# Two own-row projections in the attention loop, and whole low parts on VectorE

## The edit

The projections o and g_a leave the own pieces. Their weights become 16 pieces of 128 x 1024 in `w_split`: heads 1 to 4 of the loop each take four of them, which are half a projection (512 columns), and the result is added to the bias that was loaded ahead. In the stage behind the loop, each low part is one VectorE instruction of 2048 columns (one single piece, the first of the last gate, is GpSimd's). There is a further buffer with a slot for own pieces, the first own pieces are loaded earlier, the embedding product comes ahead of the branches, and branch A comes before branch B.

```diff
+CHUNKS = 4
+CHUNK_HEAD = 1
+for _h in range(H_B):
+    B_K.append(N_SPLIT)
+    B_Q.append(N_SPLIT + 1)
+    N_SPLIT += 2
+    if CHUNK_HEAD <= _h < CHUNK_HEAD + CHUNKS:
+        B_CH.append(N_SPLIT)
+        N_SPLIT += 4
 O_VA = 0
-O_O = O_VA + 4
-O_GA = O_O + 4
-O_GB = O_GA + 4
-O_BR = O_GB + 4
+O_GB = O_VA + 4
+O_PLE = O_GB + 4
+O_BR = O_PLE + 1
...
+        EXTRA = buf("extra", 4096)
...
-        SO, SGA, SGB = XB[:, 5120:6144], MASK, G2[:, 15360:16384]
+        SO, SGA, SGB = XB[:, 5120:6144], EXTRA[:, 0:1024], EXTRA[:, 1024:2048]
...
-        LO_DVE, LO_POOL = slice(0, 1344), slice(1344, OPC)
...
-        def own_lo(eng, ops, c, name, ns):
+        def own_lo(eng, ops, name, ns):
             for n in ns:
-                eng.wait_ge(sem("own_hi"), n - O_O + 1)
-                hi, lo = parts[(n - O_O) % len(parts)]
-                ops.tensor_tensor(lo[:, c], OWN_SLOTS[slot_of(n)][:, c], hi[:, c], ALU.subtract).then_inc(sem(name), 1)
+                eng.wait_ge(sem("own_hi"), n - O_GB + 1)
+                hi, lo = parts[(n - O_GB) % len(parts)]
+                ops.tensor_tensor(lo, OWN_SLOTS[slot_of(n)], hi, ALU.subtract).then_inc(sem(name), 1)
...
+        def chunk_tensor(pe, c):
+            pe.wait_ge(sem("k_evac"), c + CHUNK_HEAD + 1)
+            for s in range(4):
+                pe.wait_ge(w_split, B_CH[c] + s + 1)
+                wh, wl = (w.rearrange("p (k n) -> p k n", k=2) for w in seg_of(B_CH[c] + s))
+                for k in range(2):
+                    last = three(PS[4], XH[:, 2 * s + k, OWN_T], XL[:, 2 * s + k, OWN_T], wh[:, k, :], wl[:, k, :],
+                                 s == 0 and k == 0, s == 3 and k == 1)
+                last.then_inc(sem("chunk_used"), 1)
+
+        def chunk_vector(dve, c):
+            t = GATES[c // 2][0][:, HALVES[c % 2]]
+            dve.wait_ge(sem("chunk_used"), 4 * c + 4)
+            dve.wait_ge(sem("b_own_in"), 48)
+            nc.vector.tensor_tensor(t, PS[4], t, ALU.add).then_inc(sem("chunk_evac"), 1)
...
 def _(pool):
             for h in range(H_B):
-                if h + 2 < H_B:
-                    lo_mix(pool, B_KQ + 2 * h + 4)
-                    lo_mix(pool, B_KQ + 2 * h + 5)
+                for n in after_keys(h) + after_chunk(h):
+                    lo_mix(pool, n)
                 if h == H_B - 2:
                     own_x_pool(pool)
-                if h == H_B - 1:
-                    own_lo_pool(pool, range(O_O, DVE_ALONE))
                 suffix_pool(pool, h)
-            own_lo_pool(pool, range(DVE_ALONE + 1, N_OWN))
+            own_lo(pool, nc.gpsimd, "own_lo_pool", [POOL_ALONE])
...
 def _(pe):
                 if h >= 1:
                     tri_tensor(pe, h - 1)
+                if CHUNK_HEAD <= h < CHUNK_HEAD + CHUNKS:
+                    chunk_tensor(pe, h - CHUNK_HEAD)
                 z_tensor(pe, h)
+            av_tensor(pe, H_B - 2)
             pe.wait_ge(sem("k_evac"), H_B)
-            own_rows(pe, O_O, L0, PS[4:6])
-            av_tensor(pe, H_B - 2)
-            pe.wait_ge(sem("at_z"), H_B)
-            own_rows(pe, O_GA, L0, PS[2:4])
+            rows_piece(pe, O_GB, 0, L0, PS[4:6])
+            rows_piece(pe, O_GB + 1, 2, L0, PS[4:6])
+            ya_turn_tensor(pe)
+            rows_piece(pe, O_GB + 2, 4, L0, PS[4:6])
+            rows_piece(pe, O_GB + 3, 6, L0, PS[4:6], True)
             tri_tensor(pe, H_B - 1)
-            pe.wait_ge(sem("gate_evac"), 1)
-            own_rows(pe, O_GB, L0, PS[4:6])
             av_tensor(pe, H_B - 1)
+            ple_tensor(pe)
             branches_tensor(pe)
...
 def _(act):
                 k_scalar(act, h)
                 qb_scalar(act, h)
-                if h + 2 < H_B:
-                    hi_mix(act, B_KQ + 2 * h + 4)
-                    hi_mix(act, B_KQ + 2 * h + 5)
+                for n in after_keys(h):
+                    hi_mix(act, n)
...
+                if h >= 2:
+                    y_scalar(act, h - 2)
                 if h >= 1:
                     w_scalar(act, h - 1)
-                if h >= 2:
-                    y_scalar(act, h - 2)
+                for n in after_chunk(h):
+                    hi_mix(act, n)
...
                 softplus_scalar(act, h)
```

More of the change, by code:

```diff
@@ L216, in seg_of, with after_keys, after_chunk @@
             return fseg[(n - B_V0) % 4]
+        def after_keys(h):
+            return [n for n in (B_K[h] + 4, B_Q[h] + 4) if n < N_SPLIT]
+        def after_chunk(h):
+            c = h - CHUNK_HEAD
+            return [B_CH[c] + 4 + s for s in range(4)] if 0 <= c < CHUNKS else []
         def used(n):
+            if n in B_K:
+                return sem("k_done"), 2 * B_K.index(n) + 2
+            if n in B_Q:
+                return sem("qb_done"), B_Q.index(n) + 1
             if n >= B_KQ:
-                h, q = divmod(n - B_KQ, 2)
-                return (sem("qb_done"), h + 1) if q else (sem("k_done"), 2 * h + 2)
+                c = sum(n >= b for b in B_CH) - 1
+                return sem("chunk_used"), 4 * c + n - B_CH[c] + 1
             if n in B_KA:
@@ L253, in build @@
         OWN_SLOTS = [G2[:, 0:OPC], G2[:, OPC:2 * OPC], RAW[:, :], RING[:, 12288:12288 + OPC], RING[:, 14336:14336 + OPC],
-                     G2[:, 9216:9216 + OPC], G2[:, 6144:6144 + OPC]]
-        parts = [(t[:, 2 * OPC * i:2 * OPC * i + OPC], t[:, 2 * OPC * i + OPC:2 * OPC * i + 2 * OPC])
-                 for t, i in [(XR, 0), (XR, 1), (XR, 2), (SEG, 0), (SEG, 1)]]
-        LO_DVE, LO_POOL = slice(0, 1344), slice(1344, OPC)
-        DVE_ALONE = O_O + 4
+                     G2[:, 9216:9216 + OPC], G2[:, 6144:6144 + OPC], EXTRA[:, 2048:2048 + OPC]]
+        parts = [(SEG[:, OPC:2 * OPC], SEG[:, 2 * OPC:3 * OPC])]
+        parts += [(XR[:, 2 * OPC * i:2 * OPC * i + OPC], XR[:, 2 * OPC * i + OPC:2 * OPC * i + 2 * OPC]) for i in range(3)]
+        parts += [(SEG[:, 3 * OPC:4 * OPC], SEG[:, 0:OPC])]
         POOL_ALONE = O_PG
+        SLOTS_FIRST = [0, 1, 7, 6, 2, 3, 4]
+        SLOTS_TURN = [0, 1, 7, 2, 3, 4, 5]
         def slot_of(n):
-            if n < O_O:
+            if n < O_GB:
                 return (5, 0, 1, 5)[n]
[L270 to L274, removed]
+            m = n - O_GB
+            return SLOTS_FIRST[m] if m < len(SLOTS_FIRST) else SLOTS_TURN[(m - len(SLOTS_FIRST)) % len(SLOTS_TURN)]
         def before(n):
@@ L280, in wait_lo @@
         def wait_lo(eng, n):
-            eng.wait_ge(sem("own_lo_dve"), n - O_O + (1 if n < POOL_ALONE else 0))
-            eng.wait_ge(sem("own_lo_pool"), n - O_O + (1 if n < DVE_ALONE else 0))
+            if n == POOL_ALONE:
+                eng.wait_ge(sem("own_lo_pool"), 1)
+            else:
+                eng.wait_ge(sem("own_lo_dve"), n - O_GB + (0 if n > POOL_ALONE else 1))
         def load_own(sp, n):
             last = before(n)[-1:]
-            if last and last[0] >= O_O:
+            if last and last[0] >= O_GB:
                 wait_lo(sp, last[0])
@@ L298, in load_own @@
                 sp.wait_ge(sem("av_done"), 4)
-            elif n == O_O + 3:
+            elif slot_of(n) == 2:
                 sp.wait_ge(w_split, N_SPLIT)
-            else:
+            elif slot_of(n) in (3, 4):
                 sp.wait_ge(sem("qb_done"), H_B)
                 sp.wait_ge(sem("xto"), 2)
-            if n == O_O + 21:
+            if slot_of(n) == 5 and n >= O_GB:
                 sp.wait_ge(sem("av_done"), H_B)
-            sp.dma_start(OWN_SLOTS[slot_of(n)], w_own_in[n]).then_inc(sem(f"own_in{slot_of(n)}"), 16)
+            sp.dma_start(OWN_SLOTS[slot_of(n)], w_own_in[n]).then_inc(sem(f"x_or_slot_in{slot_of(n)}"), 16)
@@ L311, in own_hi @@
         def own_hi(act, ns):
             for n in ns:
-                act.wait_ge(sem(f"own_in{slot_of(n)}"), 16 * len(before(n)) + 16)
-                if n - len(parts) >= O_O:
+                act.wait_ge(sem(f"x_or_slot_in{slot_of(n)}"), 16 * len(before(n)) + 32)
+                if n - len(parts) >= O_GB:
                     act.wait_ge(sem("own_used"), n - len(parts) + 1)
-                elif n == O_O:
+                elif n == O_GB:
+                    act.wait_ge(sem("qb_done"), H_B - 1)
+                elif n == O_GB + 1:
@@ L346, in own_piece @@
             wait_lo(pe, n)
-            return [w.rearrange("p (k n) -> p k n", k=k) for w in parts[(n - O_O) % len(parts)]]
+            return [w.rearrange("p (k n) -> p k n", k=k) for w in parts[(n - O_GB) % len(parts)]]
         def chunk(banks, left, c, right, k, start, stop, first=0):
@@ L1097, in k_tensor @@
         def k_tensor(pe, h):
-            pe.wait_ge(w_split, B_KQ + 2 * h + 1)
+            pe.wait_ge(w_split, B_K[h] + 1)
             if h:
                 pe.wait_ge(sem("k_evac"), h)
+                if h > CHUNK_HEAD:
+                    pe.wait_ge(sem("chunk_evac"), min(h - CHUNK_HEAD, CHUNKS))
             else:
@@ L1338, in turn, with gate_vector, ya_turn_tensor, ple_tensor @@
             return last
-        GATES = [(SO, O_O), (SGA, O_GA), (SGB, O_GB)]
```

(114 more changed lines are left out.)

104 lines of the change are left out of this document (39 added, 65 removed).

## The program it belongs to

```python
x = layer_norm(ALPHA * x + 0.5 * swiglu(x, ffn_wg[0], ffn_wu[0], ffn_wd[0]), ...)   # hidden 2816
proj = x @ w_in + b_in        # q, k, v, o of mixer A; q, k, v of mixer B; gates g_a, g_b
y_a = head_norm(mlstm_chunkwise(q_a, k_a, v_a, i_a, log_f)) * sigmoid(o_a)           # 4 heads
y_b = stick_breaking_attention(q_b, k_b, v_b)                                        # 8 heads of 128
merged = sigmoid(g_a) * (y_a @ w_branch_a) + sigmoid(g_b) * (y_b @ w_branch_b)
x = layer_norm(ALPHA * x + merged @ w_mix_out, ...)
x = layer_norm(ALPHA * x + 0.5 * swiglu(x, second set of weights), ...)
x = layer_norm(ALPHA * x + sigmoid(x @ w_ple_gate + b) * (p @ w_ple), ...)
```

## Baseline

| what | value |
|---|---|
| median of 3 runs | 1370.24 us (1367.36 to 1388.35) |
| profiled execution, span of the slowest core | 1367.7 us |
| spans of the eight cores | 1360.3 to 1367.7 us |
| PE busy | 1303.8 us (95%) |
| DVE, ACT, POOL busy | 622.0, 451.0, 470.7 us |
| chain that ended last | PE 74%, DVE 18%, DMA 2% |
| L213, POOL low parts of 128 x 1024 | 76 of 2464 ns |

### Profiler output for the unedited kernel

How to read it: one execution, slowest core, us unless ns; L and a number is a source line. 1 busy time by engine, 2 the same in 40 slices (tenths; PEclk the granted TensorE clock), 3 DMA queues, 4 the chain that set the end, 5 groups by cost and what they waited for, 6 DMA issues and landing times.

```text
span 1367.7 us, 14323 instructions; the slowest of 8 cores (1360.3 to 1367.7 us)
## 1 busy us (share of the span) xinstructions
PE 1303.8 (95%) x6045; PEld 1079.4 (79%) x6045; DVE 622.0 (45%) x664; ACT 451.0 (33%) x489; POOL 470.7 (34%) x253
## 2 busy tenths in 40 slices
PE   7999999999999999999998998899999999989985
PEld 5788888888888888888887887888878886667864
DVE  3222222313131313131348539951244348989987
ACT  4321111111121212121214244510155657747653
POOL 3131221212121304040404324401254437858973
PEclk9999999999999999999999999999999999989998
DMA  8520111112110102020202111105212328897991
GB/s 238 162 93 30 63 34 59 49 44 62 31 63 31 62 31 82 12 92 0 93 0 62 49 63 64 45 0 154 86 64 73 102 82 263 294 318 253 346 341 75
DMA packets 29764, 139.11 MB, mean 102 GB/s; under 512 B 3830, under 2 KB 4214, under 8 KB 21124
## 3 DMA queue, kind: packets, MB, share of 16 engines
q1 hardware_dynamic: 28372, 132.34, 29.2%
q10 hardware_dynamic: 1328, 5.85, 1.5%
HBM read 137.61 MB, written 0.52 MB: 101 GB/s over the span
## 4 chain that ended last, share of the span: by engine, by line
PE 74%; DVE 18%; issue 2%; DMA 2%; ACT 2%; POOL 1%; ACTq 1%; SPq 0%; DVEq 0%
PE banks L360 21%; PE banks L361 21%; PE banks L362 21%; DVE x_transposed L328 5%; DVE segments L328 3%; PE banks L967 2%; DVE mixer L793 2%; PE banks L354 2%; PE banks L1163 1%; PE banks L975 1%; DMA raw<-in_w_split 1%; PE banks L356 1%; PE banks L1264 1%; DMA mixer<-in_w_own 1%; PE banks L672 1%
## 5 line engine op out<-in xcount | busy, mean ns | idle before, releaser
L213 POOL TENSOR_TENSOR segments<-raw,segments 128x1024 fp32r<-128x1024 f32 x76 | 186.4, 2464 | 603.6 <-ACT segments L208 603.5
L360 PE MATMUL banks<-x_transposed,segments 128*128 128x512 f32 (+1 forms) x928 | 361.0, 389 | 15.4 <-DVE x_transposed L408 9.1
L361 PE MATMUL banks<-x_transposed,segments 128*128 128x512 f32 (+1 forms) x928 | 359.7, 388 | 0.0
L362 PE MATMUL banks<-x_transposed,segments 128*128 128x512 f32 (+1 forms) x928 | 359.4, 387 | 0.0
L360 PEld LDWEIGHTS banks<-x_transposed,segments 128*128 128x128 f32 x928 | 175.7, 189 | 51.4 <-issue 12.3
L516 DVE TENSOR_TENSOR ffn_work<-ffn_work,banks 128x512 f32<-128x512 f32 x44 | 30.3, 688 | 390.0 <-ACT ffn_work L435 390.0
L362 PEld LDWEIGHTS banks<-x_transposed,segments 128*128 128x128 f32 x928 | 175.7, 189 | 35.6
L361 PEld LDWEIGHTS banks<-x_transposed,segments 128*128 128x128 f32 x928 | 175.7, 189 | 35.1
L528 DVE SCALAR_TENSOR_TENSOR x_and_later<-banks,x_and_later 128x512 f32<-128x512 f32 x176 | 120.3, 689 | 92.9 <-PE banks L362 91.7
L435 ACT ACTIVATE ffn_work<-banks 128x512 f32<-128x512 f32 x44 | 26.3, 598 | 368.1 <-PE banks L362 368.1
L360 PE MATMUL banks<-ffn_segments,ffn_hidden 128*128 128x512 f32 x352 | 137.8, 392 | 0.0
(11 more groups left out here) (237 smaller groups left out, 1768.7 us busy)
## 6 DMA issues: line engine op xcount, KB each, us to landing
raw<-in_w_split SPq DMA_DIRECT2D x99, 512.0 KB, 3.6
mixer<-in_w_own SPq DMA_DIRECT2D x34, 1024.0 KB, 9.6
own_weights<-in_w_own SPq DMA_DIRECT2D x21, 1024.0 KB, 8.4
raw<-in_w_own SPq DMA_DIRECT2D x11, 1024.0 KB, 7.8
x_and_later<-in_x_t SPq DMA_DIRECT2D x8, 512.0 KB, 7.9
x_and_later<-in_x_nat ACTq DMA_DIRECT2D x1, 4096.0 KB, 18.7
mixer<-in_b_vb SPq DMA_DIRECT2D x2, 512.0 KB, 5.2
x_and_later<-in_ln_g SPq DMA_DIRECT2D x2, 512.0 KB, 13.8
```

The source lines that it names most:

```text
L213: nc.gpsimd.tensor_tensor(lo, raw[n % 2], hi, ALU.subtract).then_inc(w_split, 1)
L360: nc.tensor.matmul(ps, lh, rh, start=start, stop=False)
L361: nc.tensor.matmul(ps, lh, rl, start=False, stop=False)
L362: return nc.tensor.matmul(ps, ll, rh, start=False, stop=stop)
```

## A guess before measuring

TensorE was taken to set the pace up to the last z of attention, the own-row stream after it. Minus 33, minus 3, plus 22 and plus 6 summed to minus 8 us: 1361 us, range 1343 to 1378.

## On the chip

Slower: a run takes 1.8% more time than it did.

The changed kernel took 1.0183 times the time of the kernel before, with a 95% interval of 1.0154 to 1.0212: it is slower; whether by more than 2% the interval leaves open. Its four runs took 1383.2, 1384.8, 1401.5 and 1402.8 us; in the last two a pair of neighbouring cores showed a clock of 0.96 where the others had about 0.98, and what follows leaves such runs out, so it explains some 14 to 16.5 us of the difference (1384.0 less 1370.2 and 1367.5, the medians of two series of the kernel before). The profiled run took 1384.75 us.

What follows compares the result with a forecast made beforehand.

Steps and rivals of the forecast that it cites:

- The price of the matmuls: Attention loop: four heads each gain 24 x 0.2275 = 5.5 us on TensorE, which sets their pace; plus 22 us.
- The low parts: Behind the loop: whole low parts on VectorE should take 2.24 us, so the split stops setting the end.
- The stretch up to the first layer norm: Behind the loop: 17 weight pieces in place of 25, so 66 us in place of 98.64; minus 33 us.
- the remainder: Second FFN: TensorE is already near its floor there, so only minus 3 us.
- A saving of 36 us behind the loop: After the last z: the saving up to the first layer norm and in the second FFN together, minus 36 us.
- the allowance for feeding: Four attention heads: four more GpSimd low parts each, with loads and casts queued behind, cost 1 to 2 us a head; plus 6.
- The other side: Attention loop: six splits a head, in series with two raw buffers, delay the triangle product 9 us a head; 1392 us.
- a stretch bound by VectorE: After the last z: a weight piece costs TensorE 2.73 us, but VectorE's 1344 columns take 3.07 us beside GpSimd.

## Looking back

### Why the prediction was wrong

The forecast was 1361 us, a gain of 8; the kernel became slower, by a ratio of 1.0183 (1.0154 to 1.0212); the traces explain some 14 to 16.5 us of that. (The forecast's own terms, minus 8 from 1370.2, give 1362.)

**The main cause.** The moved projections cost the attention loop far more than they save behind it, because to the 22 us of their matmuls came some 32 of waiting, most of it for weights that were not there in time. Over the eight cores the median from the first to the last z (the scores of a head) rose from 128.0 to 183.0 us, plus 55.0, while the stretch from the last z to the end fell from 235.7 to 193.9, minus 41.8: together plus 13.2, as the median span of the cores did (1363.0 to 1376.2). When the low parts alone became whole VectorE instructions, the kernel took 1356.0 us, 0.85% faster than before; so the rest of the change, the move with the loads and the order that go with it, costs 28 us. With the moved matmuls kept but their weights neither loaded nor split, the kernel took 1365.6 and 1368.2 us.

**What was right.** The price of the matmuls: 24 in each of four heads were to add 5.5 us a head, and with those matmuls fed from resident data, heads 2 to 4 (of 0 to 7, each from the z before to its own) took 23.5 us each against 18.06 before. The low parts: 2.24 us were estimated for 2048 columns on VectorE, 2.29 were measured. The stretch up to the first layer norm was to shrink by 33 us and shrank by 30.6; the remainder was to give 3 and gave about 10 on the two profiled cores, of which the whole low parts alone gave 4 to 5; where the rest comes from was not isolated. A saving of 36 us behind the loop was forecast, 41.8 came, so 5.8 us of the miss in the loop do not show in the time.

**The step that failed** was the allowance for feeding: "I allow 1 to 2 us a head: plus 6". Of the 55.0 us that the loop grew by, the forecast had 28: these 6, and 22 of matmuls. The step adds the busy times of GpSimd (17.6 us of a head of 23.5) and takes the rest for slack. But the pieces pass a load, a cast and a low part in turn, two raw buffers let the next load start only after the low part two pieces back, and the softplus of the head stands in ScalarE's order behind the casts. The changed kernel's ScalarE sat 45.8 us of the loop before casts whose load was missing, and TensorE 20.5 us before the triangle product (0.0 and 1.7 us in the kernel before). Measured in place of the 6 us were some 32:

- Heads 1 to 4: 18.9 us beyond the matmuls, which vanish when nothing is fed. Own loads (the 1 MB pieces for the stage behind the loop) moved from between the raw loads took 6.2 us of them off, and two more raw buffers another 6.9. The remaining 5.8 us no run undid; the traces of that last kernel put them on VectorE behind GpSimd's low parts: every one of heads 2 to 4 on the eight cores that lasted 26.0 us or more had a clamp (VectorE's first step after z) of 4.9 to 5.2 us in place of 0.69, and none of the others had one above 2.8.
- Heads 5 and 6: 7.6 us, which the forecast did not have at all. The last raw loads stood in the queue behind a wait and a 1 MB load. With both moved, and the other own loads too, the two heads lost 3.3 us of this, and head 6 was back at 18 us. The rest lies in head 5, which took 18.0 us when nothing was fed; by which way the feed holds it stays open.
- Head 7: 5.3 us, not foreseen either. On ScalarE two sigmoids and an own cast stand ahead of the eviction of the keys; on VectorE an own low part of 2.29 us and four products of together 1.67 stand ahead of the queries, which the z waited for to the end; and the z then ran at a granted clock of 0.50, 1.2 GHz, in 3.75 us in place of 1.78. This is read from the trace; no run undid it. Whole low parts alone, without the move, make this head 1.1 us longer (19.4 to 20.5).

**The other side was named, but given too little weight.** The prediction's way to 1392 us had splits in series with two raw buffers and ahead of the softplus, at 9 us a head. It was 12.4, 3.7 and 4.0 us in heads 2, 3 and 4, none in head 1, and 13 in the three heads behind them. The order on ScalarE was not the whole of it: with half of the casts put behind the softplus, the loop was still 179.3 us, since GpSimd's low parts then met VectorE's subtractions (3.40 and 3.16 us in place of 1.23 and 1.01).

**And the move had little to win.** With no feed at all the kernel took 1365.6 and 1368.2 us, about as long as before, and more than the 1356.0 of the low parts alone. Once whole low parts let TensorE all but set the pace behind the loop, a matmul costs there nearly what it costs in the loop: against that kernel the unfed one saved 26.2 us behind the loop (220.8 to 194.6) and paid 35.7 in it (129.1 to 164.8). Of these 35.7, 23.3 lie in heads 1 to 4, where the matmuls were added, so with heads 5 to 7 mended as well the move would win some 3 us (an estimate, 26.2 less 23.3). The prediction credited the move with shortening a stretch bound by VectorE; the low parts alone already bring 14.9 us behind the loop.

**What stays open:** how much of the last 5.8 us in heads 1 to 4 is the wait behind GpSimd itself and how much the slower clock after it, what holds head 5 with two raw buffers, how head 7 divides between ScalarE's and VectorE's order, and what all the mended orders and buffers together would give. None of it was tried.

### What to carry to other kernels

Work that is moved into a loop which TensorE sets costs its full price there (23.5 us a head in place of 18.06), so it gains only what the old place wasted; first measure what the old place is worth once its own bottleneck is gone. When the moved work needs weights, add up the round of load, cast and low part with the number of buffers, and look at what each engine's order puts behind it, not at busy shares: GpSimd was busy for 91 of 186 us of the loop and yet its low parts lay on the chain. In an ordered queue, a wait or a large transfer ahead of a small urgent load is paid by whoever waits for that load (9.48 us for 512 KB behind 3 MB, mostly 3.1 to 3.7 alone).

### What the runs showed of the hardware

A VectorE instruction that meets GpSimd's work can wait for it: the clamp of 128 x 1024, f32 from SBUF to SBUF, took 0.69 us with GpSimd at rest and 5.21 beside two low parts of together 4.83 us, and the 1024-column subtraction 1.23 us and, beside a low part, 3.40. The Trainium skill, "SBUF — State Buffer", in its summary of rules for kernel authors, says that when VectorE is in a two-port mode, or has two SBUF inputs while GpSimd reads SBUF, the second to issue is blocked until the first finishes. The traces agree in kind: most clamps that started inside one low part ended about 0.55 us after it. That the clamp of 5.21 us waited for two of GpSimd's instructions in a row is more than the rule says; in the next head it took 2.50 us, ending 0.55 us after the first of two, and what decides between the two is not shown.

A raw load of 512 KB in the loop mostly landed in 3.1 to 3.7 us when alone (the chain above has one of 4.11); behind 1 MB it took 6 to 8, and behind 3 MB 8 to 11 us.
